# Gated recurrence, first attention and input products resequenced on all engines

**Profile.** How to read it: one execution, slowest core, us unless ns; L and a number is a source line. 1 busy time by engine, 2 the same in 40 slices (tenths; PEclk the granted TensorE clock), 3 DMA queues, 4 the chain that set the end, 5 groups by cost and what they waited for, 6 DMA issues and landing times.

```text
span 1866.8 us, 21017 instructions
## 1 busy us (share of the span) xinstructions
PE 1491.3 (80%) x8907; PEld 947.0 (51%) x8907; DVE 581.3 (31%) x741; ACT 464.1 (25%) x657; POOL 92.8 (5%) x86
## 2 busy tenths in 40 slices
PE   4888999967666667756677667769999999989998
PEld 2876686421222212211123212217799988878887
DVE  2474555200000000000000000007655556755554
ACT  3553443100000000000000000015544445664442
POOL 1463100000000000000000000000000000000000
PEclk8988999887887887888887877879999999999999
DMA  9523688899999999999999999996354436335440
GB/s 349 163 91 121 230 255 325 340 429 428 428 428 429 428 428 429 428 428 429 429 428 428 429 429 427 429 416 236 141 197 181 180 136 225 121 129 180 180 181 23
DMA packets 97876, 565.31 MB, mean 303 GB/s; under 512 B 4780, under 2 KB 6072, under 8 KB 73240
## 3 DMA queue, kind: packets, MB, share of 16 engines
q1 hardware_dynamic: 95080, 555.81, 73.9%
q0 software_dynamic: 2112, 7.06, 1.2%
q10 hardware_dynamic: 624, 1.57, 0.3%
HBM read 563.37 MB, written 1.05 MB: 302 GB/s over the span
## 4 chain that ended last, share of the span: by engine, by line
PE 45%; DMA 44%; DVE 6%; ACT 4%; issue 1%; POOL 0%; SPq 0%; DVEq 0%; ACTq 0%; POOLq 0%
DMA ring_b<-in_w_exp_up_dram 21%; DMA ring_b<-in_w_exp_down_dram 21%; PE PS L2024 11%; PE PS L2025 11%; PE PS L2026 11%; PE PS L2353 3%; PE PS L2377 2%; PE PS L2007 1%; DVE parts L1269 1%; DMA ring_a<-in_ada_w_dram 1%; ACT parts L782 1%; PE PS L2102 1%; PE PS L2166 1%; DVE rounded L1269 1%; ACT junk L800 1%
## 5 line engine op out<-in xcount | busy, mean ns | idle before, releaser
L1269 DVE TENSOR_TENSOR parts<-ring_a,parts 128x2048 fp32r<-128x2048 f32 (+1 forms) x101 | 231.4, 2296 | 166.8 <-ACT parts L782 166.5
L2353 PE MATMUL PS<-ring_a,arena 128*32 128x512 f32 x1232 | 181.2, 717 | 113.6 <-DMA ring_a<-in_w_exp_up_dram 64.4
L782 ACT ACTIVATE parts<-ring_a 128x2048 fp32r<-128x2048 f32 (+1 forms) x101 | 191.2, 1899 | 177.2 <-PE PS L2026 177.1
L2353 PE MATMUL PS<-ring_b,arena 128*32 128x512 f32 x768 | 128.1, 801 | 103.2 <-DMA ring_b<-in_w_exp_up_dram 65.2
L1675 DVE TENSOR_TENSOR arena<-PS,arena 128x512 f32<-128x512 f32 x16 | 11.1, 692 | 572.4 <-PE PS L2353 572.4
L2353 PEld LDWEIGHTS PS<-ring_a,arena 128*32 128x32 f32 x1232 | 36.1, 120 | 250.4 <-DMA ring_a<-in_w_exp_up_dram 104.4
L1005 ACT ACTIVATE arena<-PS 128x512 f32<-128x512 f32 x16 | 9.6, 597 | 564.5 <-PE PS L2353 564.5
L2024 PE MATMUL PS<-parts,hT 128*128 128x512 f32 (+1 forms) x352 | 131.7, 374 | 9.7 <-issue 4.2
L2024 PE MATMUL PS<-hT,parts 128*128 128x256 f32 x448 | 128.0, 286 | 9.8 <-POOL hT L668 9.8
L2377 PE MATMUL PS<-ring_b,arena 128*32 128x512 f32 x720 | 99.2, 685 | 41.2 <-DMA ring_b<-in_w_exp_down_dram 41.0
L2025 PE MATMUL PS<-parts,hT 128*128 128x512 f32 (+1 forms) x352 | 128.4, 365 | 0.0
(11 more groups left out here) (326 smaller groups left out, 2211.0 us busy)
## 6 DMA issues: line engine op xcount, KB each, us to landing
ring_a<-in_w_exp_gate_dram SPq DMA_DIRECT2D x45, 2048.0 KB, 25.5
ring_b<-in_w_exp_down_dram SPq DMA_DIRECT2D x45, 2048.0 KB, 26.3
ring_a<-in_w_exp_up_dram SPq DMA_DIRECT2D x32, 2048.0 KB, 25.6
ring_b<-in_w_exp_up_dram SPq DMA_DIRECT2D x32, 2048.0 KB, 26.7
ring_a<-in_w_exp_down_dram SPq DMA_DIRECT2D x16, 2048.0 KB, 27.1
ring_b<-in_w_exp_gate_dram SPq DMA_DIRECT2D x16, 2048.0 KB, 23.4
ring_a<-in_w_up_dram SPq DMA_DIRECT2D x16, 2048.0 KB, 7.8
ring_a<-in_w_down_dram SPq DMA_DIRECT2D x16, 2048.0 KB, 7.6
```

What stands on the lines that cost most here:

```text
L782: act.activation(part_of(c, 0), raw(c), ACT.Copy).then_inc(chunk_high, 1)
L1269: dve.tensor_tensor(part_of(c, 1), raw(c), part_of(c, 0).bitcast(F32), ALU.subtract)\
L2353: ins = mm(PS[32 * j:32 * j + 32, side, :], xe[:, 2 * q + kk, :], w[:, kk, j * NB:(j + 1) * NB], start=q == 0 and kk == 0, stop=q == 3 and ...
```

**Timings so far.**

| what | value |
|---|---|
| time, median of 3 runs | 1865.0 us (1864.6 to 1865.65) |
| the profiled execution, its own time | 1868.56 us |
| span of the profiled execution | 1866.8 us |
| PE busy | 1491.3 us, 80% of the span |
| VectorE (DVE) busy | 581.3 us, 31% |
| ScalarE (ACT) busy | 464.1 us, 25% |
| GpSimd (POOL) busy | 92.8 us, 5% |
| DMA, mean over the span | 303 GB/s |
| chain that ended last | PE 45%, DMA 44%, DVE 6%, ACT 4% |

**Reference program.**

```python
proj = einsum('bsd,de->bse', h, w_in)          # 256 x 1024 by 1024 x 5376
aq, ak, av, hq, hz_f, hz_b, hi, hgate, gate_logits = split(proj, ...)
q = rope(rms_norm(q)); k = rope(rms_norm(k))   # 8 query heads, 2 key heads of 64
o_att = softmax(q k^T / 8) v                   # 256 x 256 per head
hqh = silu(hq)                                 # 4 heads of 128
log_f, k = log(forget), 1 - forget             # for each direction
# recurrence, for each direction: S_t = diag(f_t) S_{t-1} + k_t v_t^T ; o_t = S_t^T q_t
o_h = rms_norm(o_fwd + o_bwd) * silu(hgate)
ya = o_att @ w_branch_att; yh = o_hg @ w_branch_hg
merged = sigmoid(g0) * ya + sigmoid(g1) * yh
x = x + gate1 * (merged @ w_out)               # gate1 and others from silu(c) @ ada_w + ada_b
# then 16 experts, each with three 1024 x 2048 weights
```

**Change tried.** Two sets of tiles hold the factors of a level (EK, EQ), used in turn. The sums of a level are made piece by piece, each piece with its own semaphore count, and the exponentials wait for their piece alone. All levels stand between the two halves of an input product or behind one, from W4 to W7; the attention follows them, with its four sets of probabilities in tiles of their own, two homes for the turned ones, and its steps between the halves of W8 and W9. One rotation moves from GpSimd to VectorE, and two squarings from VectorE to ScalarE. The order of the slabs, the PSUM pairs and the order of work on each engine change with it. The matrix products themselves and their number stay. The diff, cut:

```diff
--- before.py
+++ after.py
-    + [("nT0a", 2), ("nT0b", 2), ("ada3", 1), ("adc3", 1)]
-    + [("W1", 2), ("W2", 2), ("W0", 2), ("lv0", 2), ("W4", 2), ("lv1", 2), ("W5", 2), ("lv2", 2), ("W3", 2)]
-    + [("lv3", 2), ("ada6", 1), ("adc6", 1), ("qT", 2), ("kT", 1), ("sc00", 2), ("sc01", 2), ("lv4", 2), ("W6", 2)]
-    + [("PT00", 2), ("pv00", 1), ("PT01", 2), ("pv01", 1), ("lv5", 2), ("sc10", 2), ("sc11", 2), ("ada7", 1)]
-    + [("lv6", 2), ("adc7", 1), ("PT10", 2), ("ada8", 1), ("pv10", 1), ("PT11", 2), ("adc8", 1), ("pv11", 1)]
-    + [("lv7", 2), ("ada9", 1), ("W7", 2), ("lv8", 2), ("adc9", 1), ("ada4", 1), ("og", 2), ("ada5", 1), ("W8", 2)]
-    + [("adr4", 1), ("adr5", 1), ("ohgT", 2), ("W9", 2), ("W10", 2), ("ya0", 2), ("ya1", 2), ("yh0", 2), ("yh1", 2)]
-    + [("ada10", 1), ("ada11", 1), ("mTa", 2, 0), ("mTb", 2, 1), ("mo0", 2, 2), ("adr10", 1, 0), ("mo1", 2, 3), ("adr11", 1, 2)]
+    + [("nT0a", 2), ("nT0b", 2), ("ada3", 1), ("adc3", 1), ("W1", 2, 3), ("W2", 2, 0), ("W0", 2, 1)]
+    + [("W4", 2, 3), ("lv0", 2, 2), ("lv1", 2, 0), ("lv2", 2, 2), ("W5", 2, 1), ("lv3", 2, 0), ("W3", 2, 3), ("lv4", 2, 2)]
+    + [("lv5", 2, 0), ("W6", 2, 1), ("lv6", 2, 2), ("lv7", 2, 0), ("ada6", 1, 1), ("W7", 2, 3), ("lv8", 2, 2), ("adc6", 1, 1)]
+    + [("qT", 2, 0), ("kT", 1, 1), ("ada7", 1, 2), ("sc00", 2, 0), ("sc01", 2, 1), ("adc7", 1, 2), ("sc10", 2, 2), ("sc11", 2, 3)]
+    + [("og", 2, 0), ("W8", 2, 1), ("PT00", 2, 2), ("PT01", 2, 3), ("pv00", 1, 2), ("pv01", 1, 3), ("ada8", 1, 0), ("W9", 2, 1)]
+    + [("PT10", 2, 2), ("PT11", 2, 3), ("adc8", 1, 0), ("pv10", 1, 2), ("pv11", 1, 3), ("ada9", 1, 0), ("ohgT", 2, 2)]
+    + [("ada4", 1, 3), ("adc9", 1, 0), ("W10", 2, 3), ("ada5", 1, 0), ("adr4", 1, 0), ("adr5", 1, 2)]
+    + [("ya0", 2, 1), ("ya1", 2, 0), ("yh0", 2, 2), ("yh1", 2, 3)]
+    + [("ada10", 1, 0), ("ada11", 1, 2), ("mTa", 2, 0), ("mTb", 2, 1), ("mo0", 2, 2), ("adr10", 1, 0), ("mo1", 2, 3), ("adr11", 1, 2)]
...
-    + [(n, n) for n in ("W1", "W2", "W0", "W4", "W5", "W3", "ada6", "W6", "ada7", "ada8", "ada9", "W7", "W8")]
-    + [("ada4", "ada4"), ("ada5", "ada5"), ("W9", "W9"), ("W10", "W10"), ("att", "ya1"), ("hg", "yh1")]
+    + [(n, n) for n in ("W1", "W2", "W0", "W4", "W5", "W3", "W6", "W7", "ada6", "W8", "ada7")]
+    + [(n, n) for n in ("W9", "ada8", "ada9", "W10", "ada4", "ada5")] + [("att", "ya1"), ("hg", "yh1")]
...
-        EK = at(28, 1024).rearrange("p (h s) -> p h s", h=HG)
-        EQ = at(32, 1024).rearrange("p (h s) -> p h s", h=HG)
+        EK = [at(kb, 1024).rearrange("p (h s) -> p h s", h=HG) for kb in (28, 4)]
+        EQ = [at(kb, 1024).rearrange("p (h s) -> p h s", h=HG) for kb in (32, 8)]
...
-        prob = [xn[:, b, :].rearrange("p (i s) -> p i s", i=4) for b in range(2)]
-        ptr = tmp[:, :].rearrange("p (k i s) -> p k i s", k=2, i=4)
+        prob = [v.rearrange("p (i s) -> p i s", i=4) for v in (xn[:, 0, :], xn[:, 1, :], at(20, 1024), at(24, 1024))]
+        ptr = [tmp[:, :], at(28, 1024)]
+        qk_squares = [tmp[:, 0:640], xn[:, 0, 0:640]]
+        og_squares = at(8, 1024)
...
             def sums(lv):
 
                 s = 1 << (lv - 1)
-                pool.wait_ge(exp_ready, lv)
                 (pfl, pfr), (xfl, _) = split(PF, s), split(XF, s)
                 (pbl, pbr), (_, xbr) = split(PB, s), split(XB, s)
                 wide = [P, HG * S // (2 * s), s]
-                pool.tensor_tensor(xfl, xfl, pfr[:, :, s - 1:s].broadcast_to(wide), ALU.add)
-                link(pool.tensor_tensor(xbr, xbr, pbl[:, :, 0:1].broadcast_to(wide), ALU.add))
-                pool.tensor_tensor(pfr, pfr, pfl[:, :, s - 1:s].broadcast_to(wide), ALU.add)
+                taken, summed = 4 * (lv - 1), 4 * (lv - 1)
+
+                pool.wait_ge(exp_ready, taken + 1)
+                if lv > 1:
+                    pool.wait_ge(sums_ready, summed - 1)
+                pool.tensor_tensor(xfl, xfl, pfr[:, :, s - 1:s].broadcast_to(wide), ALU.add).then_inc(sums_ready, 1)
+                pool.wait_ge(exp_ready, taken + 2)
+                if lv > 1:
+                    pool.wait_ge(sums_ready, summed)
+                pool.tensor_tensor(xbr, xbr, pbl[:, :, 0:1].broadcast_to(wide), ALU.add).then_inc(sums_ready, 1)
+                pool.wait_ge(exp_ready, taken + 3)
+                pool.wait_ge(sums_ready, summed + 1)
+                pool.tensor_tensor(pfr, pfr, pfl[:, :, s - 1:s].broadcast_to(wide), ALU.add).then_inc(sums_ready, 1)
+                pool.wait_ge(exp_ready, taken + 4)
+                pool.wait_ge(sums_ready, summed + 2)
                 pool.tensor_tensor(pbl, pbl, pbr[:, :, 0:1].broadcast_to(wide), ALU.add).then_inc(sums_ready, 1)
 
-            for lv in range(1, 4):
-                sums(lv)
-
-
-            pool.wait_ge(rows_in, 48)
-            pool.wait_ge(tables_in, 16)
-            pool.wait_ge(qk_rstd, 1)
-            rotate(pool, link, 0, [xn[:, 0, i * 320:(i + 1) * 320] for i in range(3)] + [xn[:, 1, 0:320]])
-            for lv in range(4, LEVELS - 1):
+            for lv in range(1, LEVELS - 1):
                 sums(lv)
 
...
-                act.activation(xk, k, ACT.Ln)
-
+                act.activation(xk, k, ACT.Ln).then_inc(log_ready, 1)
+
+            def levels(lv):
+
+                s = 1 << (lv - 1)
+                if lv == 1:
+                    act.wait_ge(log_ready, 4)
+                    act.wait_ge(factors_ready, 1)
+                else:
+                    wait_full(act, f"lv{lv - 2}")
+                pieces = ((EK, 0, XF), (EK, 1, XB), (EQ, 1, PF), (EQ, 0, PB))
+                for i, (dst, side, src) in enumerate(pieces):
+                    if lv > 1:
+                        act.wait_ge(sums_ready, 4 * (lv - 2) + i + 1)
+                    act.activation(split(dst[lv % 2], s)[side], split(src, s)[side], ACT.Exp).then_inc(exp_ready, 1)
+
...
+            levels(1)
             wait_full(act, "W0")
             for b in range(2):
                 act.activation(gq[:, 2 * b:2 * b + 2, :], bank("W0", b).rearrange("p (h s) -> p h s", h=2), ACT.Silu)\
                     .then_inc(psum_drained[pair("W0")], 1)
-
...
-            split_to(CHUNK_OF["W4"] + 3)
-            levels(1)
+            split_to(CHUNK_OF["W5"])
+            levels(2)
+            split_to(CHUNK_OF["W5"] + 1)
+            levels(3)
             wait_full(act, "W4")
             for t in range(T):
 
                 dst = qk[:, t, 0:512].rearrange("p (i g d) -> p g i d", i=4, g=2)
                 act.activation(dst, bank("W4", t).rearrange("p (g i d) -> p g i d", g=2, i=4), ACT.Copy)\
                     .then_inc(psum_drained[pair("W4")], 1)
-            split_to(CHUNK_OF["W5"] + 3)
-            levels(2)
+            split_to(CHUNK_OF["W3"])
+            levels(4)
             wait_full(act, "W5")
             for t in range(T):
                 act.activation(qk[:, t, 512:640], bank("W5", t)[:, 0:128], ACT.Copy)
                 act.activation(va[:, t, :], bank("W5", t)[:, 128:256], ACT.Copy).then_inc(psum_drained[pair("W5")], 1)
+            split_to(CHUNK_OF["W3"] + 1)
+            levels(5)
+            wait_drained(act, "W4")
+            wait_drained(act, "W5")
+            for t in range(T):
+                act.activation(qk_squares[t], qk[:, t, :], ACT.Square).then_inc(qk_sq, 1)
+            split_to(CHUNK_OF["W6"])
+            levels(6)
             act.wait_ge(qk_var, 2)
             act.activation(small[:, 80:100], small[:, 60:80], ACT.Sqrt).then_inc(qk_std, 1)
-            levels(3)
-            split_to(CHUNK_OF["W3"] + 3)
-
+            split_to(CHUNK_OF["W6"] + 1)
             for t in range(T):
                 copy_out("W3", gv[:, t, :], t)
-            levels(4)
-            copy_out("qT", aqT[:, 2:4, :].rearrange("p i s -> p (i s)"), 1)
-
...
-            softmax(0, "sc00", 4, S, 0.125, prob[0])
-            softmax(1, "sc01", 4, S, 0.125, prob[1])
-            levels(5)
-            split_to(CHUNK_OF["W6"] + 1)
+            levels(7)
+            split_to(CHUNK_OF["W7"])
+            levels(8)
             wait_full(act, "W6")
             for t in range(T):
                 act.activation(hgate[:, t, :], bank("W6", t), ACT.Silu).then_inc(psum_drained[pair("W6")], 1)
-            half_of_turned("PT00")
-
-            wait_full(act, "pv00")
-            half_of_turned("PT01")
-            levels(6)
-            softmax(2, "sc10", 4, S, 0.125, prob[0])
-            softmax(3, "sc11", 4, S, 0.125, prob[1])
-            levels(7)
-            half_of_turned("PT10")
-            wait_full(act, "pv10")
-            half_of_turned("PT11")
-            split_to(CHUNK_OF["W7"] + 1)
-            levels(8)
             split_to(CHUNK_OF["W8"])
 
             copy_out("lv8", AT[:, 1, 0].rearrange("p h s -> p (h s)"), 1)
+            copy_out("qT", aqT[:, 2:4, :].rearrange("p i s -> p (i s)"), 1)
             split_to(CHUNK_OF["W8"] + 1)
-
...
             branch_gate("W7", 0, 0)
...
             def factors(lv):
 
-                dve.wait_ge(queries_exp, lv)
```

(263 more changed lines are left out.)

81 lines of the change are left out of this document (39 added, 42 removed).

**Outcome.** New time over old: 0.9885, so faster.

| kernel | median | runs | range |
|---|---|---|---|
| before | 1865.33 us | 4 | 1864.6 to 1865.82 |
| after | 1843.62 us | 4 | 1841.92 to 1846.95 |

The ratio is 0.9885, with a 95% interval of 0.9868 to 0.9901: faster by 21.7 us. The profiled execution of the changed kernel took 1846.95 us, its span is 1844.8 us.

What follows compares the result with a forecast made beforehand. The prediction took TensorE to set the first block's pace: 14 us of idle time plus 9 us of clock make 23 us, of which 21 us reach the end, giving 1,844 us, range 1,829 to 1,858.

Steps and rivals of the forecast that it cites:

- 14 us were to be won of 23.2 us: First block, 75 to 225 us: TensorE idles 23.2 us, of which the prediction takes 14 us back.
- DMA as free: First block: DMA engines 40% busy; after this stage, free for a fifth of the time until 350 us.
- The wait that the forecast kept: At the first level: TensorE still waits, because ScalarE has to finish its logarithms and queries; no separate size given.
- 9 us were to be won: First block: mean clock 0.89 means about 33 us at half speed, up to 16 us lost, 9 us taken back.
- TensorE's work is only reordered: First block: TensorE's products stay the same and only change order; no gain was put on this.
- 21 of 23 us: After the first block: the whole expert stream can shift, so 21 of the 23 us won reach the end.
- 26.8 us as TensorE's wait for a slab: From 375 us on, with DMA at 428 GB/s: TensorE waits 26.8 us for a slab.
- one more rotation fits: VectorE, first block: busy 89.0 of 150 us before, about 93 of some 127 after; holds, with little slack.
- the 6 us forecast: VectorE gains one rotation of about 6 us, estimated from four steps of 1.5 us.
- the forecast's rival: In-order VectorE holds work back, eight levels each stall TensorE 3 us more; about 1,873 us; chance of slower 0.07.
- The rival's price: Eight levels at 3 us more each, old waits only moved, some 8 us net slower, about 1,873 us.

**Why the prediction was right.**

**The main cause.** TensorE sets the pace of the first block, and from the first input product to the first product with branch weights the same matmuls took 195.2 us instead of 213.9 us. Of the 18.7 us, 10.0 us are idle time that is gone (23.2 us to 13.3 us) and 8.7 us are busy time (190.7 us to 182.0 us). Of the busy time 5.9 us are less work at the lower clock level, 3.8 us are attention's products with the values, which now run in pairs, and 1.0 us goes the other way. The idle time was won by two things together: a loose level chain, which is two homes for the exponentials and sums by piece, and the new order, which puts levels between product halves, queries' and keys' normalising in bits between splits, and attention behind. What was run of each without the other gained nothing. With levels behind the products, one home and whole sums, the rest of the new order kept, the kernel took 1878.6 us, where the kernel before took 1868.6 us: slower by 0.5%. With two homes and sums by piece alone, in the old order, it took 1871.6 us against 1864.2 us: slower by 0.45%. With all of it, it is faster by 1.2%, and with any one of the three undone still by 0.3 to 0.6%. Two things were not tried: the whole new order with the old chain, and the place of attention, the squarings and the PSUM pairs by themselves.

**Idle time: 14 us were to be won of 23.2 us.** Net it is 10.0 us, because of a new wait of 4.1 us; by subtraction it would be 14.1 us without that one, which no run shows. The step that was missing is the order of the weight slabs. The forecast took DMA as free where it was 40% busy, and looked at no slot: the changed order gives the attention's branch weights the slot of W10, the last input product, so they are asked for at 223.9 us and are split at 241.2 us, and TensorE waits. The wait that the forecast kept, at the first level for ScalarE, is there with 2.2 us, down from 4.0 us.

**Clock: 9 us were to be won.** The term was too large: TensorE was busy at the lower level (1.2 GHz) for 34.7 us before and for 22.9 us after, which gives back 5.9 us. The busy time as a whole fell by 8.7 us, but that it is near the 9 us is luck. The forecast held that TensorE's work is only reordered, and put nothing for the products with the values: sixteen matmuls that took 7.63 us take 3.88 us, as the two key heads' products, which write different halves of PSUM's partitions, now stand next to each other. The step from idle time to clock is shown only roughly. From 125 to 150 us the granted clock was 0.71 before with 7.0 us idle, and 1.00 after with 2.8 us idle. The Trainium skill, "TensorE: Matmul & The Clock Gate", "Part 1: The HAM clock gate", says that the clock is gated by how busy the engine has been recently; these windows agree, but from 175 to 200 us of the kernel after the clock was 0.86 with no idle time at all. Nor does the sum of the idle time give the loss: with the levels put behind the products TensorE idled 22.7 us, nearly as before the change, and was busy 181.5 us, as after it.

**The way to the end: 21 of 23 us.** Here the forecast was a little too careful, since nothing was lost: from the first branch product to the end it is 1603.6 us before and 1603.4 us after, and between 1600.6 and 1605.0 us in all nine traces, whether the stage ahead was 195 or 228 us long. The expert stream, full at 428 GB/s from 375 us on, starts earlier: its first slab is asked for at 266.3 us in place of 285.6 us. The forecast also read 26.8 us as TensorE's wait for a slab. That is the time of the slab's transfer; TensorE's waits for slabs are at most 3.0 us each between 375 and 1200 us. Nothing in the sum used it.

**The sum.** 18.7 us in the stage and nothing behind it make a little less than the 21.7 us measured between medians; the interval of the ratio, 0.9868 to 0.9901, is 18.5 to 24.6 us. The rest of the profiled pair's 22.0 us is 3.2 us ahead of the stage, in unchanged code, where one execution was at 0.50 of the clock and the other at 0.97. So 1,844 us against a measured 1,843.6 us is closer than the reasoning earned: idle time and clock gave some 7 us less than forecast, and the paired products, the way to the end and a piece of chance of about 3 us made it up.

**VectorE's slack.** The forecast held that one more rotation fits. It does: VectorE is busy 121.5 us of the stage against 121.7 us before. The rotation that came over took 4.8 us in place of the 6 us forecast, as its last six steps, of 0.5 us each, ran while GpSimd stood idle; the forecast had taken its size from steps of 1.5 us that had GpSimd's adds beside them. But the slack is only there in the order chosen. With normalising and both rotations in one piece, TensorE stood 16.3 us for one split and the kernel took 1853.1 us where the kernel before took 1865.3 us, so 7 to 8 us of the gain were lost. That is the kind of loss that the forecast's rival named, VectorE holding splits and factors back, though at one split and not at each of eight levels. The rival's price is not worked out: eight levels of 3 us are 24 us, of which the forecast kept some 8 us without saying what takes off the rest.

**What the forecast didn't see.** It priced each part as if it took away waits of its own. Undone one at a time, levels between product halves are worth 10 us, two homes 13 us and sums by piece 16 us, 39 us in all; undone together they cost 31 us, still more than the whole gain of 21.7 us. And the loss with whole sums isn't at the levels: ScalarE, in order, stands 5 to 6 us at each of three levels for GpSimd's last sum, its splits of the next weights come late, and TensorE waits 10.3 us for splits, where it was 5.5 us, and 6.6 us for a bank of PSUM, where it was nothing.

**What to carry to other kernels.**

When TensorE waits on a serial chain that other engines share with its supply of weights, look at what stands behind each wait in those engines' order: the cost can show up at the next split or drain, and not at the chain's own product. Price a loosened chain and a new order together; either alone can be slower than the kernel one began with. When the order of work changes, write down for each slab whose slot it takes, as an order that is good for the engines can make a transfer wait for the wrong predecessor. And look at which products become neighbours: two of 64 columns that write different halves of PSUM's partitions ran in the time of one here.

**What the runs showed of the hardware.**

- Matmuls with weights of 128x64 and 512 columns of data, written by turns to the lower and the upper half of PSUM's partitions, started in pairs 0.01 us apart, and eight of them took 1.9 us. Written to one half alone, four took 1.9 us (kernel after and before, granted clock 1.00 in both).
- GpSimd's adds of 128x512 took 1.05 to 1.15 us beside a VectorE that was idle, copied or reduced, and 3.1 to 3.3 us beside a long split. One began at 105.89 us, the split on VectorE ran from 104.86 to 108.09 us, and the add ended at 109.22 us, 1.1 us later, as if it had only then begun. The Trainium skill, "SBUF — State Buffer", "Who interferes with whom", says that a VectorE instruction with two inputs in SBUF, as the split is, contends with a GpSimd instruction that reads SBUF, over a shared pair of ports with an exclusive lock; the trace agrees. It made a level's cycle with whole sums 9.4 to 10.4 us instead of an expected 8 us.
- The same holds the other way round: four of six rotation steps on VectorE took 1.5 us beside GpSimd's adds in the kernel before, and the same steps 0.5 us with GpSimd idle in the kernel after.
- The time until the first input product differs between executions of the same code: it started at 44.70, 44.78, 46.14, 46.17, 46.21, 49.33, 50.19, 50.47 and 50.70 us in nine traces. In the two compared, the granted clock from 28 to 34 us was 0.97 (start at 46.14 us) and 0.50 (start at 49.33 us). That is a spread of 6 us, so a single pair of executions can't resolve a change of 0.3% here.
